# Gate columns of the first modulation moved into the first output projection

### Which function is being tuned?

```python
cond = jax.nn.silu(c)
for i in range(DEPTH):
    mod = (cond @ w_mod[i] + b_mod[i]).reshape(-1, N_SUBLAYERS, N_MOD, D_MODEL)
    ...
def _sublayer(x, fn, mod_j, g, b, weight):
    shift, scale, gate = mod_j[:, 0, None, :], mod_j[:, 1, None, :], mod_j[:, 2, None, :]
    y = fn(x * (1 + scale) + shift)
    return _layernorm(DEEPNORM_ALPHA * x + weight * gate * y, g, b)
def _swiglu(h, w_in, w_out):
    gate, up = jnp.split(h @ w_in, 2, axis=-1)
    return (jax.nn.silu(gate) * up) @ w_out
```

### Which lines change?

The last 1024 of the 3072 columns of the first modulation (the gate) are no longer loaded and multiplied in the opening: the second half's tile is 512 columns wide there. TensorE makes 16 sums, the first 12 once the first half is done. The eight gate tiles (128 x 1024) are loaded by the same queue after blocks 1 to 8 of the first output projection, into two buffers; VectorE multiplies and adds them between its conversions, and TensorE sums them ahead of the last two blocks.

```diff
                         if u >= ring:
                             sp.wait_ge(mod_used[u % 2], (u - ring) // 2 + 1)
-                        w = A["w_mod"][0][u // 2 * P:u // 2 * P + P, u % 2 * MODU:u % 2 * MODU + MODU]
-                        sp.dma_start(mod_first[u % ring], w).then_inc(first_loaded[u % ring], 16)
+                        n = 2 * D - MODU if u % 2 else MODU
+                        w = A["w_mod"][0][u // 2 * P:u // 2 * P + P, u % 2 * MODU:u % 2 * MODU + n]
+                        sp.dma_start(mod_first[u % ring][:, 0:n], w).then_inc(first_loaded[u % ring], 16)
...
                         for unit in after.get(i, []):
                             load_mod(nxt, unit)
+                        k = i - 23
+                        if st.kind == "ffn" and st.args[0] == 0 and 0 <= k < DC:
+                            if k >= 2:
+                                sp.wait_ge(gate_used, k - 1)
+                            sp.dma_start(gate_w[k % 2][:, :], A["w_mod"][0][k * P:k * P + P, 2 * D:3 * D]).then_inc(gate_loaded[k % 2], 16)
...
+            def gate_rows(k):
+                dve.wait_ge(gate_loaded[k % 2], 16 * (k // 2 + 1))
+                if k == 0:
+                    ts(gate_acc[:, :], gate_w[0][:, :], cond[:, 0:1], None, ALU.mult).then_inc(gate_used, 1)
+                    return
+                dve.wait_ge(gate_used, k)
+                stt(gate_acc[:, :], gate_w[k % 2][:, :], cond[:, k:k + 1], gate_acc[:, :], ALU.mult, ALU.add).then_inc(gate_used, 1)
...
                 for i in range(g.n - 1):
                     convert(g.b + i + 2)
+                    if st.kind == "ffn" and st.args[0] == 0 and 1 <= i <= DC:
+                        gate_rows(i - 1)
...
+                if st.kind == "ffn" and st.args[0] == 0:
+                    dve.wait_ge(gate_sum, 1)
+                    link(tt(modc[:, 16:24], ps[:, 5, 0:8], vcol(16, 8), ALU.add))
+                    link(ts(gw[:, :], modc[:, 16:24], 0.5, None, ALU.mult))
...
                 def ending(b):
+                    if st.kind == "ffn" and st.args[0] == 0:
+                        pe.wait_ge(gate_used, DC)
+                        for c in range(DC):
+                            m = pe.matmul(ps[:, 5, c:c + 1], gate_acc[:, c * P:c * P + P], ones[:, 0:1], start=True, stop=True)
+                        m.then_inc(gate_sum, 1)
...
-                for c in range(24):
+                for c in range(16):
+                    if c % 12 == 0:
+                        pe.wait_ge(mod_used[c // 12], DC)
                     m = pe.matmul(ps[:, 7, c:c + 1], mod_acc[:, c // 12, c % 12 * P:c % 12 * P + P], ones[:, 0:1], start=True, stop=True)
```

More of the change, by code:

```diff
@@ L420, in program @@
         fstat = at("fstat", [P, 32], room(128))
+        gate_w = [at(f"gate_w{i}", [P, D], o_s1 + 4 * (8 + 4 * i) * S) for i in range(2)]
+        gate_acc = at("gate_acc", [P, D], o_hf)
         mod_row = at("mod_row", [P, 512], o_s1)
@@ L540, in program @@
         stored = sem("stored")
+        gate_loaded, gate_used, gate_sum = [sem("gate_loaded0"), sem("gate_loaded1")], sem("gate_used"), sem("gate_sum")
         s = {k: sem(k) for k in SEMS}
@@ L1246, in coefficients @@
                     i, j = divmod(sub, SUB)
-                    sums = ps[:, 7, 0:24].rearrange("p (j i) -> p j i", j=6)
                     if sub:
                         sums = ps[:, 7, 0:32].rearrange("p (i j) -> p j i", i=4)[:, 0:6, :]
-                    link(tt(modc[:, :].rearrange("p (j i) -> p j i", j=6), sums,
-                            vcol(72 * i + 24 * j, 24).rearrange("p (j i) -> p j i", j=6), ALU.add))
+                        link(tt(modc[:, :].rearrange("p (j i) -> p j i", j=6), sums,
+                                vcol(72 * i + 24 * j, 24).rearrange("p (j i) -> p j i", j=6), ALU.add))
+                    else:
+                        link(tt(modc[:, 0:16], ps[:, 7, 0:16], vcol(0, 16), ALU.add))
                     if sub:
@@ L1287, in modulation @@
                     dve.wait_ge(first_loaded[u % ring], 16 * (u // ring + 1))
-                    w = mod_first[u % ring]
+                    r = slice(0, 2 * D - MODU if half else MODU)
+                    w, total = mod_first[u % ring][:, r], mod_acc[:, half, r]
                     if k == 0:
-                        ts(mod_acc[:, half, :], w, cond[:, 0:1], None, ALU.mult).then_inc(mod_used[half], 1)
+                        ts(total, w, cond[:, 0:1], None, ALU.mult).then_inc(mod_used[half], 1)
                         return
                     dve.wait_ge(mod_used[half], k)
-                    stt(mod_acc[:, half, :], w, cond[:, k:k + 1], mod_acc[:, half, :], ALU.mult, ALU.add).then_inc(mod_used[half], 1)
+                    stt(total, w, cond[:, k:k + 1], total, ALU.mult, ALU.add).then_inc(mod_used[half], 1)
                 dve.wait_ge(s["cond_ready"], 1)
@@ L1335, in dve_init @@
                 spread(n)
-                gates(0, n)
             def gated(st, n, g, c):
@@ L2179, in pe_init @@
                 m.then_inc(s["vec_turned"], 1)
-                for half in range(2):
-                    pe.wait_ge(mod_used[half], DC)
                 pe.wait_ge(s["z_in"], 1)
```

### What did one profiled run look like?

How to read it: one execution, slowest core, us unless ns; L and a number is a source line. 1 busy time by engine, 2 the same in 40 slices (tenths; PEclk the granted TensorE clock), 3 DMA queues, 4 the chain that set the end, 5 groups by cost and what they waited for, 6 DMA issues and landing times.

```text
span 2941.5 us, 49856 instructions
## 1 busy us (share of the span) xinstructions
PE 2702.2 (92%) x20791; PEld 2595.1 (88%) x20791; DVE 1844.8 (63%) x2120; ACT 1310.9 (45%) x1534; POOL 1386.6 (47%) x1081
## 2 busy tenths in 40 slices
PE   3999879999987999999988999999779989889998
PEld 3998779999987999999976999999769989589998
DVE  6566766566576765665667665765755555674654
ACT  2444444354455544445454543544444434344442
POOL 0890849839634495693970297495470000000000
PEclk9999889999999999999989999999889989799999
DMA  7775548657655675675750576676645534143453
GB/s 282 249 258 182 187 154 271 240 197 268 228 188 177 208 260 211 225 264 183 258 180 29 188 265 233 213 255 214 190 145 196 186 132 150 51 129 130 158 182 118
DMA packets 357447, 576.24 MB, mean 196 GB/s; under 512 B 22271, under 2 KB 297914, under 8 KB 357178
## 3 DMA queue, kind: packets, MB, share of 16 engines
q1 hardware_dynamic: 357306, 574.29, 57.6%
HBM read 573.20 MB, written 1.05 MB: 195 GB/s over the span
## 4 chain that ended last, share of the span: by engine, by line
PE 74%; POOL 9%; DVE 6%; ACT 4%; issue 3%; DMA 2%; SPq 1%; POOLq 0%; DVEq 0%; ACTq 0%
PE ps L2007 61%; POOL mod_acc L681 6%; PE ps L2059 4%; POOL mod_w L676 2%; PE ps L2067 1%; DMA mod_w<-in_w_mod_dram 1%; ACT whi L720 1%; DVE wlo L1215 1%; PE ps L2575 1%; PE ps L2189 1%; PE ps L2194 1%; PE ps L2148 1%; DVE z L1342 1%; DMA raw<-in_ffn_w_in_dram 1%; POOL pool_tick L667 0%
## 5 line engine op out<-in xcount | busy, mean ns | idle before, releaser
L1215 DVE TENSOR_TENSOR wlo<-raw,whi 128x2048 fp32r<-128x2048 f32 x387 | 976.3, 2524 | 581.7 <-ACT whi L720 580.3
L2007 PE MATMUL ps<-H_hi,whi 128*128 128x256 f32 x3712 | 1059.1, 285 | 21.5 <-issue 8.7
L2007 PE MATMUL ps<-H_lo,whi 128*128 128x256 f32 x3712 | 1053.2, 284 | 0.0
L2007 PE MATMUL ps<-H_hi,wlo 128*128 128x256 f32 x3712 | 1053.1, 284 | 0.0
L720 ACT ACTIVATE whi<-raw 128x2048 fp32r<-128x2048 f32 (+1 forms) x402 | 759.9, 1892 | 638.0 <-DMA raw<-in_ffn_w_in_dram 250.1
L681 POOL TENSOR_TENSOR mod_acc<-mod_acc,mod_w 128x512 f32<-128x512 f32 x429 | 774.7, 1833 | 0.0
L2007 PEld LDWEIGHTS ps<-H_hi,whi 128*128 128x128 f32 x3712 | 715.8, 193 | 28.8 <-issue 23.6
L2007 PEld LDWEIGHTS ps<-H_lo,whi 128*128 128x128 f32 x3712 | 715.8, 193 | 1.2 <-issue 1.0
L2007 PEld LDWEIGHTS ps<-H_hi,wlo 128*128 128x128 f32 x3712 | 715.4, 193 | 0.0
L2007 PE MATMUL ps<-A_hi,whi 128*128 (+1 forms) x1944 | 556.8, 286 | 15.4 <-DVE wlo L1215 15.2
L2007 PE MATMUL ps<-A_hi,wlo 128*128 (+1 forms) x1944 | 553.5, 285 | 0.0
(11 more groups left out here) (388 smaller groups left out, 2865.6 us busy)
## 6 DMA issues: line engine op xcount, KB each, us to landing
raw<-in_ffn_w_in_dram SPq DMA_DIRECT2D x176, 1024.0 KB, 5.2
mod_w<-in_w_mod_dram SPq DMA_DIRECT2D x180, 768.0 KB, 5.5
raw<-in_ffn_w_out_dram SPq DMA_DIRECT2D x88, 1024.0 KB, 4.9
raw<-in_w_gate_up_dram SPq DMA_DIRECT2D x22, 1024.0 KB, 5.1
raw<-in_ssm_w_in_dram SPq DMA_DIRECT2D x20, 1024.0 KB, 7.5
raw<-in_w_in_dram SPq DMA_DIRECT2D x14, 1024.0 KB, 5.0
raw<-in_diff_w_in_dram SPq DMA_DIRECT2D x12, 1024.0 KB, 7.3
raw<-in_w_down_dram SPq DMA_DIRECT2D x11, 1024.0 KB, 4.8
```

The lines of the kernel that those rows point to most:

```text
L1215: tt(wlo[b % RAW][:, r], raw[b % RAW][:, r], whi[b % RAW][:, r].bitcast(F32), ALU.subtract).then_inc(w_lo, 1)
L2007: m = pe.matmul(out, l, r, start=first and i == 0, stop=last and i == 2, skip_group_check=rest)
```

### How long did it take before?

| what | value |
|---|---|
| median of 3 runs | 2946.64 us (2943.91 to 2947.2) |
| the profiled execution's own time | 2943.36 us |
| its span | 2941.5 us |
| TensorE busy | 2702.2 us (92%) |
| VectorE busy | 1844.8 us (63%) |
| ScalarE busy | 1310.9 us (45%) |
| bytes moved by DMA | 576.24 MB, 196 GB/s over the span |

### What was expected?

Loads were taken to limit the opening, and the queue's wait for gate buffers, until the block just loaded is converted, to limit the projection: 2946.6 - 12 (opening) + 39 (projection) = about 2973 us, range 2957 to 2986.

### What happened to the run time?

New time over old: 1.0092, so slower.

The changed kernel takes 2975.92 us (median of 4 runs, 2971.11 to 2979.45) against 2946.92 us (median of 4, 2943.91 to 2950.89): the ratio is 1.0092, with a 95% interval of 1.0080 to 1.0104. It is about 29 us slower. The profiled execution took 2977.58 us, its span is 2975.8 us; the page still has TensorE at 91%, VectorE at 62% and 576.24 MB moved, so the averages hardly tell that anything happened.

A forecast was written before the change was run, and what follows sets the result against it.

The forecast's parts named there:

- the opening's gain: Opening: 4.19 MB fewer loads, 11.9 us at 353 GB/s, 10 counted, plus 2 us from fewer sums: about 12 us gained.
- the projection's loss: First output projection: 103 us from block 3's load, where eleven blocks of 5.75 took 63; about 39 us lost after the lead.
- only 2 of the sums' 3.4 us would be kept: Opening, TensorE: sums fall from 48 to 32 passes, about 3.4 us less, of which 2 us was counted.
- A cycle of about 12 us: Projection's load queue: landing 5.0, ScalarE 1.9, VectorE 2.3 to 3.1, gate row 1.2, gate tile about 1.5; six cycles, 71 us.
- Then 15 us to the last row, 3 of sums and 14 for the last two blocks: Projection after block 9's load: 15 us until block 10 and last row, 3 sums, 14 last blocks, partly at lower clock.
- The gate rows themselves would be free: Output projection, VectorE: gate products of 1.2 us each fit its idle time of over 3 us before each conversion.
- The other side: Projection: three-block lead absorbs the waits, each block converted well within 5.75 us of issue; near 2937 us; faster had chance 0.05.

### Why was the prediction right?

It foresaw 2973 us in a range of 2957 to 2986, and 2975.92 was measured. The main cause of the slowdown, as it said, is a wait: from the third gate tile on the load queue does not go on until the weight block that it has just issued is converted (TensorE, without a wait in this projection before, waited 27.8 us), because the gate row that frees the buffer stands behind that conversion in VectorE's program. With two more gate buffers and everything else kept, the kernel took 2935.39 us; with that row put ahead of the conversion, still two buffers, 2935.56 us; and the old kernel with such a wait alone added took 2965.73 us where it takes 2946.28. Not every step had the right size, and that the total came so near is partly luck: the opening's gain was put 2.4 us too low and the projection's loss 3.2 us too low, and the two misses take from each other.

- **The opening gains about 12 us.** In the trace it gained 14.4 us by the load of block 3 of the projection; the changed kernel without any gate work ran 10.7 us faster than the old one, with an interval of 8.0 to 14.7. The parts: VectorE's last product ended 9.4 us earlier (10 foreseen), the sums took 3.4 us less (3.4 foreseen) and began 0.5 us before that product's end, where they had begun after it. The step that failed is that only 2 of the sums' 3.4 us would be kept. All of it was, and since the first wide products ran at half the pace for 3.5 us in place of 6.0, about 1 us came on top.
- **A cycle of about 12 us, 71 us from block 3's load to block 9's.** Measured 73.4: the first two cycles took 13.4 and 12.6 us, the third 12.1, the last three 11.6 to 11.9. Landing and the gate tile together took 6.2 to 6.7 us, 6.5 foreseen, but with the share of landing 5.8 to 6.3 in place of 5.0. Most of the first cycles' excess is VectorE beside GpSimd: the first conversion took 3.06 us, the later ones 2.29, and the first three gate rows 1.78, 1.71 and 1.71, while the rows after GpSimd's end at 225.08 took 1.28. The Trainium skill says in "SBUF — State Buffer", section "Who interferes with whom", that a VectorE instruction with two SBUF inputs contends with a GpSimd instruction that reads SBUF; the gate rows agree, 1.71 against 1.28 us. The two conversions that began about 0.1 us ahead of a GpSimd instruction (at 204.09 and 216.21) kept their 2.29 us, and the GpSimd instruction beside each took 2.74. The rest of the excess is the landing of the first two blocks, some 0.4 us longer than that of the last ones.
- **Then 15 us to the last row, 3 of sums and 14 for the last two blocks.** Measured 15.0, 3.6 and 16.9 to the last addition. The last term was mis-sized: the kernel with four buffers, at a granted clock of 1.00 there, took 15.1 us for these products (and 1.84 for the sums), so 14 was too little even without a lower clock; and after 9.0 us without work the changed kernel did the sums and the first of these products at 0.5, the 1.2 GHz level. The sum was 103 us and 108.9 were measured; the stretch before was counted as 63 and is 66.7 to the same point. So the loss was put at 39 us (103 less 63 is 40) and is 42.2; less the 14.4 of the opening that is 27.8, as far as the changed kernel lies behind at the end of the first sublayer.
- **The gate rows themselves would be free.** VectorE's idle time ahead of a conversion was put at over 3 us; in the old kernel's projection, from 209 us on, it was 2.5 to 3.6, still more than a row of 1.28. But the rows were inside the cycle, where each lengthens it by its 1.3 to 1.8 us. Where the queue does not hang on them they are nearly free: with four buffers the projection was 1.8 us longer than before, sums included.
- **The other side, that three blocks of lead absorb the waits because each block is converted within 5.75 us of its issue.** That condition did not hold in the old kernel either: the block issued at 208.37 was converted at 218.43, 10.1 us later. The 5.75 us are the distance between blocks, of which more than one was under way. The three blocks lasted two cycles; TensorE's first wait, 1.1 us, came 23 us after block 3's load, and from there it waited in every cycle. The lead did absorb the shorter waits of the kernel with the row ahead of the conversion (33.5 us of them).

The profiled execution of the changed kernel ended 34.3 us after that of the old one, 6.5 more than at the end of the first sublayer. This was gathered in later stages, 5.4 us of it in the state-space layer, where both run the same program. The kernel without any gate work lost 9.6 us against the old one in that layer, so the moved work is not needed for it; its profiled execution was 13.9 us ahead at the end of the first sublayer and ended 0.8 us ahead. Executions of one kernel differ by 7 to 14 us, and no run here looked for the cause.

### What carries over to other kernels?

Before putting a load behind a "buffer free" wait into an in-order queue, look which instruction frees the buffer, and what stands ahead of it in its engine's program: if that waits for a load that the same queue has just issued, the queue runs one block at a time, and the spare bandwidth and the idle engines did not help here. Here the remedy was one line's place or two buffers, and turned 29 us of loss into 11 us of gain. The lead of a pipeline must be counted against the cycle that the wait makes (about 12 us against 5.75), not against the time of the added work (1.3 to 1.8 us). The Trainium skill says in "Perfetto Trace Analysis", section "Optimization Strategy", that the same gap repeating on the engine that should be saturated can mean too few buffers; the trace agrees as far as it goes (gaps of 3.4 to 6.1 us once per block, gone with two more buffers), but here they went as well with the two buffers kept and the order changed.

### What did the runs show of the hardware?

The profile's column of the granted clock (the seventh value behind the stretch, 1.00 for the 2.4 GHz level) did not show the slow start of the old kernel. These windows cover the first wide products of the opening, first of the kernel before, then of the kernel after:

```profile
66.40:72.40 6.00, 6.00 (x28) 6.00 (x29) 6.00 (x16) 4.82 (x5) 0.00 (x0) 1.00 0.01 3
72.40:80.60 8.20, 8.20 (x70) 8.20 (x68) 2.38 (x3) 0.00 (x0) 6.25 (x8) 1.00 0.00 0
```

```profile
53.00:56.50 3.50, 3.50 (x16) 3.50 (x17) 3.50 (x9) 3.46 (x4) 0.00 (x0) 0.50 0.73 230
56.50:66.70 10.20, 9.89 (x82) 9.68 (x80) 4.79 (x10) 1.86 (x4) 6.18 (x8) 0.99 0.01 2
```

In the kernel before the column reads 1.00 in both, yet 28 products take 6.00 us (0.21 each) and then 70 take 8.20 (0.12 each), the same two paces that the kernel after shows at 0.50 and 0.99. The spacing of the products told the pace where the column did not. Both kernels had TensorE on the one-column sums just before (10.37 and 6.96 us, then 2.1 us of waiting) and still began the wide products at the slow pace.
